# Mixture-of-experts stage of a two-layer block: all rows through all experts, or rows sorted by expert in 23 runs of 128

## What was changed

Only the rows that chose an expert are computed with it. Each row is copied twice into a DRAM buffer that is sorted by expert, where every expert starts at a multiple of 128 rows, so 2,048 copies fill at most 23 runs of 128 rows. The rows are now the stationary operand and the weights the moving one. Two buffers on the chip hold a whole expert each (gate, up and down projection, 8.65 MB in bf16). Even turns take the runs from the front, odd turns from the back; an indirect DMA brings a new expert into a buffer where the expert of that buffer changes, and its index is out of bounds, so that nothing is moved, where it does not. Seven experts are cast to bf16 from DRAM to DRAM in earlier stages, three behind the mixer's input weights of layer 0 and four behind those of layer 1; the eighth is cast straight into the second buffer. The norm, the router and the final norm work on rows as partitions. Results go to DRAM, are gathered per token with 16 indirect DMAs, weighted and summed.

```diff
+NSLOT = 23
+PIECES = ((0, 512), (8192, 512), (16384, 384))
+DOWN = 22528
+EWN = 33792
...
+        def second_out():
+            after(pe, P, "attn")
+            pe.wait_ge(*V.at("wrs"))
+            for c in range(8):
+                ins = mm(banks[7][:, 0:8], shb[:, c, :], wr[:, c, :], start=(c == 0), stop=(c == 7))
+            ins.then_inc(*P.up("crow"))
...
+            def logits(hh):
+                pe.wait_ge(*V.at(("out", 1, 8 * hh + 7)))
+                group(banks[3 - 2 * hh][0:8, :], [(wrs[:, c, :], X(c, hh)) for c in range(8)], ("logits", hh))
+            def rows(t, half):
+                if t >= 2:
+                    pe.wait_ge(*A.at(("xt", t - 2, half)))
+                if t == 1:
+                    pe.wait_ge(*V.at("crow"))
+                for c in range(4):
+                    ins = nc.tensor.transpose(banks[4 + 2 * (t % 2) + half][:, c * 128:(c + 1) * 128],
+                                              xs[:, 4 * half + c, t * 128:(t + 1) * 128], ident[:])
+                ins.then_inc(*P.up(("rows", t, half)))
...
+            for hh in range(2):
+                for oc in range(8):
+                    n = hh * 8 + oc
+                    pe.wait_ge(*ring_in(("out", 1, oc // 2)))
+                    if n >= 3:
+                        pe.wait_ge(*V.at(("out", 1, n - 3)))
+                    v = ring_ap(("out", 1, oc // 2), 12, 256)
+                    group(banks[n % 3][:], [(v[:, kc, (oc % 2) * 128:(oc % 2 + 1) * 128], ym[kc][:, HS[hh]]) for kc in range(12)],
+                          ("out", 1, n))
+                    if hh:
+                        rows(oc // 2, oc % 2)
+                if hh == 0:
+                    logits(0)
+            for g in range(4):
+                P.mark(("used", ("out", 1, g)))
+            end("out1")
+            logits(1)
+            for t in range(4, 8):
+                for half in range(2):
+                    rows(t, half)
...
         def experts():
-            for e in range(8):
-                tag = ("exp", e)
-                pe.wait_ge(*moe_in.at("all"))
-                pe.wait_ge(*A.at(("gT", 1)))
-                for hh in range(2):
-                    pe.wait_ge(*V.at(("before", tag)))
-                    group(banks[6 + hh][:], [(sel8[:, e * 128:(e + 1) * 128], gT[:, HS[hh]])], ("bg", e, hh))
-                pe.wait_ge(*A.at(("bg", e, 1)))
-                unit(tag, None)
+            def rows(s):
+                pe.wait_ge(*hrow_in[s % 3].at(s))
+                if s:
+                    pe.wait_ge(*A.at(("hT", s - 1)))
+                for c in range(8):
+                    ins = nc.tensor.transpose(banks[7][:].bitcast(BF16)[:, c * 128:(c + 1) * 128],
+                                              hrow[s % 3][:, c * 128:(c + 1) * 128], identb[:])
+                ins.then_inc(*P.up(("hT", s)))
+            def first(s, p):
+                t, (c0, n) = 3 * s + p, PIECES[p]
+                if p == 0:
+                    pe.wait_ge(*A.at(("hT", s)))
+                if t >= 2:
+                    pe.wait_ge(*V.at(("act",) + divmod(t - 2, 3)))
+                pe.wait_ge(*ew_in[s % 2][p].at(s))
+                w = EW[s % 2][:, c0:c0 + 16 * n].rearrange("p (k n) -> p k n", k=8)
+                for i in range(2):
+                    group(banks[2 * (t % 2) + i][:, 0:n],
+                          [(hT[s % 2][:, kc * 128:(kc + 1) * 128], w[:, kc, i * n:(i + 1) * n]) for kc in range(8)],
+                          ("gate" if i == 0 else "value", s, p))
+            def turn(s, p):
+                pe.wait_ge(*V.at(("act", s, p)))
+                if s or p:
+                    pe.wait_ge(*A.at(("aT",) + divmod(3 * s + p - 1, 3)))
+                for c in range(PIECES[p][1] // 128):
+                    ins = nc.tensor.transpose(banks[6][:].bitcast(BF16)[:, c * 128:(c + 1) * 128],
+                                              actr[s % 2][:, p * 512 + c * 128:p * 512 + (c + 1) * 128], identb[:])
+                ins.then_inc(*P.up(("aT", s, p)))
+            def down(s):
+                pe.wait_ge(*ew_in[s % 2][3].at(s))
+                pe.wait_ge(*A.at(("aT", s, 1)))
+                if s:
+                    pe.wait_ge(*V.at(("y", s - 1)))
+                w = EW[s % 2][:, DOWN:EWN].rearrange("p (k n) -> p k n", k=11)
+                for ks in (range(8), range(8, 11)):
+                    for i in range(2):
+                        if ks[0] == 8:
+                            pe.wait_ge(*A.at(("aT", s, 2)))
+                        for kc in ks:
+                            ins = mm(banks[4 + i][:], aT[s % 2][:, kc * 128:(kc + 1) * 128], w[:, kc, HS[i]], start=(kc == 0),
+                                     stop=(kc == 10))
+                        if ks[0] == 8:
+                            ins.then_inc(*P.up(("down", s, i)))
+            pe.wait_ge(*G.at("identb"))
+            rows(0)
+            for s in range(NSLOT + 1):
+                if s < NSLOT:
+                    first(s, 0)
+                if s:
+                    turn(s - 1, 2)
+                    down(s - 1)
+                if s < NSLOT:
+                    first(s, 1)
+                    turn(s, 0)
+                    first(s, 2)
+                    turn(s, 1)
+                    if s + 1 < NSLOT:
+                        rows(s + 1)
             end("moe")
...
+        def second_out():
+            after(act, A, "attn")
+            for t in range(8):
+                cols = slice(t * 128, (t + 1) * 128)
+                act.wait_ge(*P.at(("logits", t // 4)))
+                for half in range(2):
+                    act.wait_ge(*P.at(("rows", t, half)))
+                    op(xs[:, 4 * half:4 * half + 4, cols],
+                       banks[4 + 2 * (t % 2) + half][:].rearrange("p (c n) -> p c n", c=4), AF.Copy).then_inc(*A.up(("xt", t, half)))
+                act.wait_ge(*A.at(("xt", t, 1)))
+                op(h2[t][:].rearrange("p (c n) -> p c n", c=8), xs[:, :, cols], AF.Square,
+                   accum_out=ssq[:, t:t + 1]).then_inc(*A.up(("ssq", t)))
+                act.wait_ge(*A.at(("ssq", t)))
+                op(tln[:, t:t + 1], ssq[:, t:t + 1], AF.Ln, bias=EPS, scale=1.0 / D).then_inc(*A.up(("tln", t)))
+                act.wait_ge(*A.at(("tln", t)))
+                op(rs2[:, t:t + 1], tln[:, t:t + 1], AF.Exp, scale=-0.5).then_inc(*A.up(("rs2", t)))
...
+        def second_out():
+            after(dve, V, "attn")
+            dve.wait_ge(*moe_in.at("all"))
+            dve.wait_ge(*rows_in.at("front"))
+            nc.vector.tensor_copy(shb[:], mod[1][:, 24:32].unsqueeze(2).to_broadcast([128, 8, 128])).then_inc(*V.up("shb"))
+            tt(wrs[:], wr[:], gs[1][1][:].unsqueeze(2).to_broadcast([128, 8, 8]), ALU.mult).then_inc(*V.up("wrs"))
...
+            def row(t):
+                cols = slice(t * 128, (t + 1) * 128)
+                w = trow[t % 2][:].rearrange("p (c n) -> p c n", c=8)
+                dve.wait_ge(*A.at(("rs2", t)))
+                stt(w, xs[:, :, cols], rs2[:, t:t + 1], gsrow[:].rearrange("p (c n) -> p c n", c=8), ALU.mult,
+                    ALU.mult).then_inc(*V.up(("trow", t)))
+                dve.wait_ge(*V.at(("trow", t)))
+                tt(h2[t][:], trow[t % 2][:], shrow[:], ALU.add).then_inc(*V.up(("h2", t)))
...
         def route():
...
+            done(nc.vector.reduce_sum(nr[:], cmp8[:], axis=AX))
+            done(nc.vector.memset(ones8[:], 1.0))
+            done(nc.vector.tensor_tensor_scan(rend[:], ones8[:], nr[:], 0.0, ALU.mult, ALU.add))
+            done(tt(rbase[:], rend[:], nr[:], ALU.subtract))
...
+            done(ts(sB[:], rr[:], -2.0, u2[:, 0:1], ALU.mult, ALU.add))
+            done(stt(sA[:], rr[:], 2.0, sB[:], ALU.mult, ALU.subtract))
+            done(tt(sA[:], sA[:], isA[:], ALU.mult))
+            done(tt(sA[:], sA[:], sB[:], ALU.add))
+            done(stt(rb[:], rb[:], -128.0, rk[:], ALU.mult, ALU.add))
+            done(stt(q[:], sA[:], 128.0, rb[:], ALU.mult, ALU.add))
+            done(nc.vector.tensor_copy(qi[:], q[:]), "q")
+            kk, cB, skk, cA = (moe_c[:, 23 + 23 * i:46 + 23 * i] for i in range(4))
...
+            done(nc.vector.tensor_copy(erp[:, 2:NSLOT], er[:, 0:NSLOT - 2]))
+            done(tt(ld[:], er[:], erp[:], ALU.not_equal))
+            done(tt(ld[:], ld[:], lim[:], ALU.mult))
+            done(ts(ixf[:], er[:], 128.0, moe_c[:, 115:116], ALU.mult, ALU.add))
+            done(tt(ixf[:], ixf[:], ld[:], ALU.mult))
...
+        def final():
+            def tokens(t):
+                w = yo[t % 4]
+                dve.wait_ge(*yg_in[t % 3].at(t))
+                if t >= 4:
+                    dve.wait_ge(*y_st[t % 4].at(t - 4))
+                stt(w[:].rearrange("p (c n) -> p c n", c=8), yg[0][t % 3][:].rearrange("p (c n) -> p c n", c=8), g1[:, t:t + 1],
+                    xs[:, :, t * 128:(t + 1) * 128], ALU.mult, ALU.add).then_inc(*V.up(("sum0", t)))
+                dve.wait_ge(*V.at(("sum0", t)))
```

(198 more changed lines are left out.)

323 lines of the change are left out of this document (213 added, 110 removed).

## What the kernel has to compute

```python
# layer 0: conv + LRU mixer, then a dense SwiGLU; layer 1: attention + long convolution mixer, then the experts
xp = xp + pm[2][:, None, :] * yp                    # residual of the mixer
hp = modulate(rmsnorm(xp, n2), pm[3], pm[4])
...
def moe_swiglu(h, w_router, b_router, e_gate, e_up, e_down):
    logits = (ht @ w_router).astype(F32) + b_router.astype(F32)
    probs = jax.nn.softmax(logits, axis=-1)
    top_p, top_i = lax.top_k(probs, TOP_K)          # 2 of 8 experts
    top_p = top_p / jnp.sum(top_p, axis=-1, keepdims=True)
    gates = jnp.sum(jax.nn.one_hot(top_i, N_EXPERTS, dtype=F32) * top_p[..., None], axis=1)
    hg = jnp.einsum('td,edf->tef', ht, e_gate)      # d = 1024, f = 1408
    hu = jnp.einsum('td,edf->tef', ht, e_up)
    act = jax.nn.silu(hg) * hu * gates[..., None].astype(ht.dtype)
    out = jnp.einsum('tef,efd->td', act, e_down)
...
xp = xp + pm[5][:, None, :] * fp
y_prompt = rmsnorm(xp, final_norm)
```

## The kernel as it stood

| what | us |
|---|---|
| median of 3 executions (2959.48 to 2964.27) | 2960.33 |
| the profiled execution's own time | 2959.87 |
| its span on the slowest core | 2958.8 |
| TensorE busy in the span | 2063.3 (70%) |
| VectorE busy | 1041.7 |
| ScalarE busy | 742.5 |
| matmuls `bank<-h,ring`, of all stages (x4400) | 1002.4 |
| matmuls `bank<-actt,ring`, the down projections (x1760) | 381.5 |
| share of the chain of waits on the matmul helper, line 364 | 54% |

### One profiled run, no edit

How to read it: one execution, slowest core, us unless ns; L and a number is a source line. 1 busy time by engine, 2 the same in 40 slices (tenths; PEclk the granted TensorE clock), 3 DMA queues, 4 the chain that set the end, 5 groups by cost and what they waited for, 6 DMA issues and landing times.

```text
span 2958.8 us, 25860 instructions; the slowest of 8 cores (2933.8 to 2958.8 us)
## 1 busy us (share of the span) xinstructions
PE 2063.3 (70%) x9394; PEld 881.9 (30%) x9394; DVE 1041.7 (35%) x1458; ACT 742.5 (25%) x1152; POOL 160.5 (5%) x184
## 2 busy tenths in 40 slices
PE   0353133379981556376655888859999999999997
PEld 0121011124440221122222333314444444444443
DVE  0134655422221152534461333333333333333333
ACT  0315455231103453111014445241101011011011
POOL 2000000100011000000000000000000010000000
PEclk9976666689995785688877999979999999999998
DMA  9812000445476501211103001604563563636531
GB/s 177 110 20 37 0 0 0 58 64 78 60 111 91 87 0 35 100 61 67 57 1 54 1 1 13 98 1 64 74 87 50 79 85 53 98 48 89 86 52 57
DMA packets 199164, 170.53 MB, mean 58 GB/s; under 512 B 14091, under 2 KB 184843, under 8 KB 199040
## 3 DMA queue, kind: packets, MB, share of 16 engines
q0 software_dynamic: 176128, 133.70, 32.3%
q1 hardware_dynamic: 22912, 35.18, 3.6%
HBM read 297.02 MB, written 5.54 MB: 102 GB/s over the span
## 4 chain that ended last, share of the span: by engine, by line
PE 62%; DVE 15%; ACT 8%; DMA 7%; issue 6%; another core or an unknown queue 0%; POOL 0%; DVEq 0%; ACTq 0%; SPq 0%; POOLq 0%
PE bank L364 54%; DMA ring<-l_w_mod 4%; PE bank L661 1%; PE bank L670 1%; PE bank L671 1%; PE bank L662 1%; DMA ring<-l_w_in 1%; DVE xc L1126 1%; DVE cvh L1240 1%; DVE rec L1345 1%; ACT h L755 1%; PE bank L390 1%; DVE sp L1303 1%; DVE Ys L1309 1%; DVE a L1141 1%
## 5 line engine op out<-in xcount | busy, mean ns | idle before, releaser
L364 PE MATMUL bank<-h,ring 128*128 128x512 bf16 (+1 forms) x4400 | 1002.4, 391 | 148.2 <-DMA ring<-l_w_in 45.9
L364 PEld LDWEIGHTS bank<-h,ring 128*128 128x128 bf16 (+1 forms) x4400 | 436.2, 100 | 710.7 <-issue 226.8
L364 PE MATMUL bank<-actt,ring 128*128 128x512 bf16 x1760 | 381.5, 379 | 16.1 <-DVE actt L1183 14.3
L841 ACT ACTIVATE sgt<-bank 128x512 f32<-128x512 f32 x220 | 131.3, 597 | 646.9 <-PE bank L364 646.9
L1159 DVE SCALAR_TENSOR_TENSOR x<-bank,mod,x 128x512 f32<-128x512 f32 x192 | 144.1, 751 | 344.0 <-PE bank L364 344.0
L1180 DVE TENSOR_TENSOR sgt<-sgt,bank 128x512 f32<-128x512 f32 x176 | 121.0, 688 | 385.9 <-PE bank L364 385.9
L364 PEld LDWEIGHTS bank<-actt,ring 128*128 128x128 bf16 x1760 | 171.6, 98 | 226.0 <-issue 20.8
L364 PE MATMUL bank<-ymix,ring 128*128 128x512 bf16 x640 | 147.3, 391 | 67.4 <-DMA ring<-l_w_out 30.3
L364 PE MATMUL bank<-xcb,wa 128*128 128x512 bf16 x32 | 16.6, 617 | 227.3 <-ACT xcb L806 227.3
L364 PE MATMUL bank<-ring,Ys 128*128 128x512 bf16 x512 | 121.6, 403 | 57.4 <-DVE Ys L1309 57.4
L1183 DVE TENSOR_TENSOR actt<-sgt,bg 128x512 bf16<-128x512 f32 x176 | 121.8, 692 | 18.7 <-DVE sgt L1180 0.5
(11 more groups left out here) (206 smaller groups left out, 1741.1 us busy)
## 6 DMA issues: line engine op xcount, KB each, us to landing
ring<-l_w_mod POOLq DMA_DIRECT2D x24, 1024.0 KB, 34.8
ring<-l_exp_down POOLq DMA_DIRECT2D x32, 704.0 KB, 8.7
ring<-iFm SPq DMA_DIRECT2D x16, 1024.0 KB, 7.8
ring<-l_exp_gate POOLq DMA_DIRECT2D x16, 1024.0 KB, 10.1
ring<-l_exp_up POOLq DMA_DIRECT2D x16, 1024.0 KB, 12.0
ring<-l_w_in POOLq DMA_DIRECT2D x11, 1024.0 KB, 27.6
ring<-l_w_out POOLq DMA_DIRECT2D x8, 768.0 KB, 14.3
ring<-l_exp_gate POOLq DMA_DIRECT2D x8, 768.0 KB, 6.9
```

Of the source, the lines that this page charges most:

```text
L364: ins = mm(out, lhsT, rhs, start=(i == 0), stop=(i == len(pairs) - 1))
L841: op(sgt[n % 3][:], banks[4 * (jj % 2) + hh][:], AF.Silu).then_inc(*A.up(("sgt", tag, jj, hh)))
```

## On the chip

Faster: a run takes 8.7% less time than it did.

The kernel with the change takes 2708.43 us where the one before takes 2962.3 us in the same comparison: a ratio of 0.9128, with a 95% interval of 0.9091 to 0.9165. The forecast of 2540 us, with a range of 2445 to 2680 us, was 168 us too low, and the measured time lies outside that range. In some executions the cores of one half of the chip had a lower granted clock and took some per cent longer; ratios, and the differences of the experiments to the kernel after, leave these out, and the medians 2962.3, 2708.43 and (further down) 2548.72 us, which each hold one of them, are 2960.3, 2701.5 and 2546.9 us without it. The profiled execution's slowest core is core 7, with a span of 2696.2 us.

What follows compares the result with a forecast made beforehand. TensorE alone was taken to bound the kernel before from about 1980 us. Expert start 2010, runs 405, weight waits 50, gathers 45 and casts 30 summed to 2540 us, range 2445 to 2680 us.

Steps and rivals of the forecast that it cites:

- the casts of the experts in DRAM: 28 casts use DMA engines idle from 300 to 450 us and in layer 1, where small loads must pass them: 30 us.
- end of attention, with the casts' cost: Attention ends at 1868 us in the kernel before; the casts add 30 us.
- from there to the first run: Output projection, then transposes, serial routing, scatters and reading back, 30 us more than before: experts start at 2010 instead of 1980 us.
- 23 runs with the waits for weights: Expert stage: 66 matmuls at 0.221 us plus 3 us per run, about 405 us in all, plus 50 us of waits.
- gathers, final norm, store: Kernel's end: the gathers cost about what the old final norm did, 45 us.
- the 26 to 62 us for a load of 8.65 MB: Run stage, one expert's weights: 62 us at the casting queue's 140 GB/s, 26 us at the other queue's 330 GB/s.
- The rival of the prediction: Casts (433 us) block GpSimd's queue, LRU stage waits, loads hide nothing: about 2993 us; chance of slower by over 0.2%: 0.03.

## Looking back

### Why the prediction was wrong, and why the kernel is 9% faster

The kernel became 254 us faster (2962.3 to 2708.43 us) because the experts' matmuls went down from 4,224 to 23 runs of 66 (counted in matmuls of 512 columns): some 935 us of them became a stage of 404 us. The forecast named this rightly and said 2540 us; the measured time is 2708 us. The main cause of the 168 us is one term: the casts of the experts in DRAM were priced at 30 us, a figure that no row stood behind, and the casts of four experts that run in the middle of layer 1 alone cost some 160 us. With those four left out the kernel took 2542.16 us; with one of them moved to layer 0 and three beside attention, all seven kept, it took 2548.72 us.

Term by term, on the slowest core (the forecast, then the measured):

| step | forecast us | measured us |
|---|---|---|
| end of attention, with the casts' cost | 1898 | 2070.6 |
| from there to the first run | 142 | 170.1 |
| 23 runs with the waits for weights | 455 | 403.9 |
| gathers, final norm, store | 45 | 51.6 |
| span | 2540 | 2696.2 |

The end of attention. The prediction said that the 28 casts use DMA engines that are idle, and that small loads which must pass them cost 30 us. The first half is right: in layer 0 the LRU stage (the linear recurrence) has no transfer on its chain, and from its first to its last block it took 291 us before and after, with the DMA engines at a share of 1.00. The second half failed. Three small transfers stand one after the other on the chain of layer 1's middle: the store of the key cache, whose landing frees the convolution's buffers, the convolution weights, and the filter's weights. Before they took 4, 2 and 5.5 us; with casts beside them they took 50, 46 and 75 us, 160 us more. They carry 1.5 MB together, beside casts of 35 MB. Most of what they wait for is packets: with the casts' rows cut to a quarter, the same bytes at the same 109 to 110 GB/s, they took 20, 22 and 24 us. The prediction had counted the casts' share of the DMA engines and never the wait of a small transfer behind a cast packet of 2.35 us, once per row of its own.

That it is once per row is counted in the traces. From 1070 to 1095 us, within the store of the key cache, the casts' queue and the store's queue moved 193 packets each, and the store has one packet per row. When three casts ran behind attention instead, the load of the router weights beside them, 32 KB in 1,024 pieces, took 153.6 us where 3.6 us stood without them, and the two queues moved 274 and 273 packets in 40 us of it. The Trainium skill, in "DMA: Bandwidth & Descriptors", section "Queues, rings and completion order", says that each DMA engine takes turns between the queues it has work for, a packet at a time, and that a packet typically holds some 9 to 17 descriptors. Turns between the queues are what these traces show; but a turn was a single row here, and the measurement decides.

Beside the casts, transfers of 64, 128 and 256 rows (the rotary key, the convolution weights, the key cache; 4, 8 and 16 rows per engine) landed in 19.8, 27.4 and 50.5 us, which is 30.7 us for 12 more rows, on average 2.6 us each; beside casts with quarter rows they took 10.7, 14.8 and 19.8 us, 0.8 us for each more row, where a cast packet is 0.51 us. The part that does not grow with the rows, some 10 and 8 us, was not taken apart.

Another 32 us of that step are not the late casts': the store of 5.9 MB of zeros, into the buffer for the sorted rows, met the last load of layer 0's input weights, 45.8 us on the chain where 17.3 us stood before. With the zeros moved to attention that load took 11.2 us, and attention's own weights took 27 us more, so that the kernel gained nothing from it. The prediction did not have this term at all. Some 10 us of the 203 us by which attention ended later are left without a cause.

From attention to the first run. The prediction allowed 30 us more than before; it was 58 us. The two broadcast rows that the router needs took 43.4 us beside the direct load of the eighth expert; with that load held back until they were there, they took 6.7 us.

The runs. The prediction was near in the matmuls and too high in the waits. A run takes 16.9 us, 0.7 us less than the forecast, and TensorE waited for weights 8 us in all where 50 us were put. Of the 26 to 62 us for a load of 8.65 MB the lower end was the right one: these loads do not cast, and each stood on the chain with 24 to 25 us, where two runs take 34 us. The rate of the casting queue did not bear on them.

That the kernel with the casts moved, at 2548.72 us, comes so near the forecast is in part luck: 51 us too many for the runs stand against the 32 us of the zeros and 28 us too few behind attention.

The rival of the prediction, that casts block GpSimd's queue and the LRU stage waits, did not come about: the stage kept its 291 us. Where the order on that queue did matter was with the casts placed behind the output projection's loads: the small loads after attention waited 234 us, and the kernel took 2723 us.

The cause of the 160 us is shown by leaving out the casts (2542 us), by moving them (2549 us) and by cutting their rows (2653 us). Of the wait for the broadcast rows, that it is the eighth expert's load is shown by holding it back. A casting rate above 110 GB/s was not tried, and the 31 us of the zeros were moved, never removed.

### What to carry to other kernels

Background DMA is free only where no small transfer stands on the chain: before placing it, list the transfers that end a wait in that stretch, however few bytes they carry, and count their rows or pieces per DMA engine. Give a background transfer short rows, or issue it behind what the next stage needs and ahead of any issue that waits for that stage's end. The share of the DMA engines says how much room there is for bytes, and little about how long a small transfer takes: with full engines the same store took 50 us beside long rows and 20 us beside short ones.

### What the runs showed of the hardware

- Casts from DRAM to DRAM moved 110 GB/s (bf16 written), with the engines at 99%, and rows of a quarter of the length moved 109 GB/s. The casting loads into the chip had moved 140 GB/s in the kernel before, by their 133.70 MB and their 32.3% of the span, and while an expert was loaded without a cast the engines moved 377 GB/s, other transfers included.
- With such casts in flight a load of 18 KB took 27.4 us and one of 6 KB right behind it 46.0 us, beside casts with rows a quarter as long 14.8 and 22.0 us; with the casts moved away each took 1.6 us.
- Two queues with work took turns row by row: 193 packets each in 25 us for a store of 4 KB rows beside casts of 12 to 22 KB rows, and 274 and 273 in 40 us for a load in pieces of 32 bytes, which took 2.4 us for each of its pieces per engine.
- Full DMA engines did not slow the compute beside them: attention took 257.4 us beside casts and 258.5 us without, the LRU stage 291 us in both.
- An indirect DMA whose indices are all out of bounds still took GpSimd 1.0 us to issue, as did one that loads: all 92 of the run stage took 0.995 to 1.061 us, so 92 us of an engine that had the time.
